# Router on unnormalised rows, norm root applied to the scores, and experts' tokens gathered from h four experts at a time

## What was changed

- The router's weights are multiplied by the norm's gain early (`router_g`), and the shift times the router is computed during attention (`router_shift`). The router then multiplies `h` itself, with four feature tiles side by side in 32-row strips of one bank, and the strips are summed by a matmul. The squares go through ones-column matmuls that leave one sum per token; its root's reciprocal scales the scores.
- The affinities' maxima, exp and sums are merged into fewer instructions, and the first max8 reads PSUM.
- `tok` is made from the seeded accumulators of h, scaled by the root's reciprocal; gain and shift are applied per feature (`pair_gain`) when a gathered tile leaves PSUM. The separate transposes of `x_in` are gone.
- Only experts 0 to 3 are picked first; their tokens are gathered in four pairs of feature tiles, the later two between the first expert's products. Experts 4 to 15 are gathered in groups of four within experts 1, 2 and 3.
- The second expert has five loads of its own ahead (`extra`), two of them in the new `once`; they follow the ring's third and fourth load. 12 x 16 - 17 = 175 loads are left that wait for a slot.

```diff
+        once = r4.take(2, SLOT)
...
-        extra = [gated[:, :, :].rearrange("p a c -> p (a c)"), squares_flat[:, 0:SLOT], squares_flat[:, SLOT:2 * SLOT]]
+        extra = [gated[:, :, :].rearrange("p a c -> p (a c)"), once[:, 0, :], once[:, 1, :],
+                 squares_flat[:, 0:SLOT], squares_flat[:, SLOT:2 * SLOT]]
         EXTRA = len(extra)
...
             for s in range(SLOTS, SLOTS + AHEAD):
                 first_load(s)
-            expert_load(extra[0], 0, 1, sem("extra_0"))
             for s in range(2, SLOTS):
                 wait_free(sp, FIRST["experts"] + s)
                 first_load(s)
-            sp.wait_ge(sem("sumsq_ready"), NORM["experts"])
-            for s in range(1, EXTRA):
-                expert_load(extra[s], s, 1, sem(f"extra_{s}"))
-            sp.wait_ge(sem("pe_mark"), PE_MARK["h_seeded"])
+                for b in ((0, 1, 2), (3, 4), (), ())[s - 2]:
+                    expert_load(extra[b], b, 1, sem("extra_in"))
+            sp.wait_ge(sem("h_seeded"), TT)
             sp.dma_start(gain_row, final_norm_g_2.partition_broadcast(P)).then_inc(sem("gain_row_in"), 16)
             for u in range(EXP_SLOTS):
                 reused_load(u)
...
+            pe.wait_ge(sem("router_in"), 16)
+            for k in range(KD):
+                last = mm(ps[:, 7, 0:EXPERTS], mod[:, 3 * KD + k, 0:1].to_broadcast([P, P]), router[:, k, :],
+                          start=(k == 0), stop=(k == KD - 1))
+            last.then_inc(sem("pe_mark"), 1)
...
                                       slot(n)[:, k * 512 + o * P:k * 512 + o * P + P], src[:, k, :],
                                       start=(k == 0), stop=(k == 3))
                     done(last)
-            square_product("w_out", 4, merged, bank0=4, halves="merged_ready")
-
-
-            sum_squares("experts", KD, T, 0)
-            for k in range(KD):
-                last = mm(ps[32 * (k // 4):32 * (k // 4) + 32, 2, (k % 4) * P:(k % 4) * P + P],
-                          mod[:, 5 * KD + k, 0:1].to_broadcast([P, 32]), ident, start=True, stop=True)
-            last.then_inc(sem("pe_mark"), 1)
-            pe.wait_ge(sem("router_in"), 16)
-            for t in range(TT):
-                for k in range(KD):
-                    if t == 0 and k % 2 == 0:
-                        pe.wait_ge(sem("modulated"), SHIFTED["experts"] + k // 2 + 1)
-                    last = mm(ps[:, 1, t * EXPERTS:(t + 1) * EXPERTS], x_in[:, k, t * P:t * P + P], router[:, k, :],
-                              start=(k == 0), stop=(k == KD - 1))
-            last.then_inc(sem("pe_mark"), 1)
...
-            for t in range(TT):
-                last = pe.transpose(ps[0:EXPERTS, 0, t * P:t * P + P], aff[:, t, :], ident)
-            last.then_inc(sem("pe_mark"), 1)
-            for k in range(2, KD):
-                last = rows(k)
-            last.then_inc(sem("pe_mark"), 1)
...
+            def routed(first):
+
+                for k in range(first, first + 4):
+                    g = 32 * (k % 4)
+                    if k % 2 == 0:
+                        pe.wait_ge(sem("h_updated"), 4 * 6 + k // 2 + 1 + (k == KD - 2))
+                    last = mm(ps[g:g + 32, 4, 0:T], router_g[:, k, :], h[:, k, :], start=(k < 4), stop=(k >= 4))
+                return last
+
+            def row_sums(square, first=False, stop=False):
+
+                for t in range(TT):
+                    last = mm(ps[:, 5 + t, 0:1], square[:, t * P:t * P + P], ones[:, 0:1], start=first, stop=stop)
+                return last
+
+            for j in range(4):
+                n = FIRST["w_out"] + j
+                wait_full(pe, n)
+                for o in range(2):
+                    for k in range(KD):
+                        if j == 0 and o == 0 and k % 4 == 0:
+                            pe.wait_ge(sem("merged_ready"), k // 4 + 1)
+                        last = mm(ps[:, 4 + j, o * T:o * T + T], slot(n)[:, k * 256 + o * P:k * 256 + o * P + P],
+                                  merged[:, k, :], start=(k == 0), stop=(k == KD - 1))
+                done(last)
+                if j == 2:
+                    pe.wait_ge(sem("mod_ready"), 4)
+                    routed(0)
+            pe.wait_ge(sem("h_updated"), 4 * 6 + 3)
+            pe.wait_ge(sem("squares_added"), 5)
+            row_sums(h_sq[:, 0, 0, :], first=True)
+            row_sums(h_sq[:, 0, 1, :])
+            routed(4).then_inc(sem("pe_mark"), 1)
+            for a in range(2):
+                pe.wait_ge(sem("squares_ready"), SQ_ALL + 4 + a)
+                last = row_sums(h_sq[:, 3, a, :], stop=(a == 1))
+            last.then_inc(sem("pe_mark"), 1)
+            pe.wait_ge(sem("route_taken"), 1)
+            for t in range(TT):
+                last = mm(ps[:, 7, t * EXPERTS:(t + 1) * EXPERTS], route[:, t * P:t * P + P], const("group_sum"),
+                          start=True, stop=True)
+            last.then_inc(sem("pe_mark"), 1)
+            seed(0, 0)
+            pe.wait_ge(sem("aff_ready"), 1)
+            for t in range(TT):
+                last = pe.transpose(ps[0:EXPERTS, 4, t * P:t * P + P], aff[:, t, :], ident)
+            last.then_inc(sem("pe_mark"), 1)
+            seed(0, 1).then_inc(sem("h_seeded"), 1)
             seed(1, 0)
-            seed(1, 1)
-            pe.wait_ge(sem("aff_taken"), 1)
-            seed(0, 0)
-            seed(0, 1).then_inc(sem("pe_mark"), 1)
+            seed(1, 1).then_inc(sem("h_seeded"), 1)
+            pe.wait_ge(sem("mod_taken"), 7)
+            for i in range(2):
+                for r in range(2):
+                    last = mm(ps[64 * r:64 * r + 64, 7, KD * i:KD * i + KD],
+                              ident.rearrange("p (c i) -> p i c", i=2)[:, i, :], gain_mod[:, 2:4, r:KD:2],
+                              start=True, stop=True)
+            last.then_inc(sem("pe_mark"), 1)
+            pe.wait_ge(sem("std_ready"), len(NORMS) + 1)
+            for k in range(KD):
+                last = mm(ps[32 * (k // 4):32 * (k // 4) + 32, 5, (k % 4) * P:(k % 4) * P + P],
+                          mod[:, 5 * KD + k, 0:1].to_broadcast([P, 32]), ident, start=True, stop=True)
+            last.then_inc(sem("pe_mark"), 1)
             pe.wait_ge(sem("slots_chosen"), 1)
-            pe.wait_ge(sem("rows_copied"), 1)
             for t in range(TT):
                 last = pe.transpose(ps[:, 6, t * EXPERTS:(t + 1) * EXPERTS], slot_t[0:EXPERTS, t * P:t * P + P],
                                     ident[0:EXPERTS, 0:EXPERTS])
             last.then_inc(sem("pe_mark"), 1)
-            pe.wait_ge(sem("pick_ready"), 1)
-
...
+            def gather(k, bank, column, first):
+
+                o = ps[:, bank, column:column + GROUP * CAP]
                 for t in range(TT):
                     w = tok[:, t, :].rearrange("p (j c i) -> p j i c", j=KD // 2, i=2)[:, k // 2, k % 2, :]
-                    last = mm(o, w, picks[:, t, first:first + n, :], start=(t == 0),
-                              stop=(t == TT - 1))
+                    last = mm(o, w, picks[:, t, first:first + GROUP, :], start=(t == 0), stop=(t == TT - 1))
                 return last
 
...
+            def gather_pair(j):
+
+                if j >= 2:
+                    pe.wait_ge(sem("x_exp_taken"), j - 1)
+                for k in (2 * j, 2 * j + 1):
+                    last = gather(k, 5 + j % 2, (k % 2) * P, 0)
+                last.then_inc(sem("x_exp_product"), 1)
+
+            def gather_group(g):
+
+                for k in range(KD):
+                    last = gather(k, 4 + k // 4, (k % 4) * P, GROUP * g)
+                    if k % 4 == 3:
+                        last.then_inc(sem("x_exp_product"), 1)
+
...
                                       start=(j == 0), stop=(j == 3))
                     done(last)
 
-                pe.wait_ge(sem("x_cur_ready"), more + (e + 1))
-                pe.wait_ge(sem("x_exp_taken"), 2 if early else 2 + KD)
+                if e == 0:
+                    gather_pair(0)
+                    gather_pair(1)
+                else:
+                    pe.wait_ge(sem("x_cur_ready"), more + e)
+                    pe.wait_ge(sem("x_exp_taken"), taken)
                 for m in range(2):
                     for j in range(4):
-                        product(m, j, x_cur)
+                        if e == 0 and m == 0:
+                            pe.wait_ge(sem("x_exp_taken"), j + 1)
+                        product(m, j, (lambda k: x_exp[:, k, 0:CAP]) if e == 0 else (lambda k: x_cur[:, k, :]))
+                        if e == 0 and m == 0 and j < 2:
+                            gather_pair(2 + j)
...
-            spread(0, 0)
-            expert(0, 0, take_first, early=True)
+            pe.wait_ge(sem("pick_ready"), 1)
+            pe.wait_ge(sem("rows_copied"), TT)
+            pe.wait_ge(sem("gate_rows_ready"), 1)
+            expert(0, 0, take_first, 0)
 
...
-            with pe.Fori(0, EXPERTS - 3) as i:
```

(157 more changed lines are left out.)

78 lines of the change are left out of this document (37 added, 41 removed).

## The computation

```python
def modulate(h, shift, scale):
    return h * (1 + scale) + shift

def expert_choice_moe(h, w_router, w_gate, w_up, w_down):
    b_, length, _ = h.shape
    cap = EC_CAPACITY_FACTOR * length // N_EXPERTS          # 2 * 256 // 16 = 32 tokens per expert
    aff = jax.nn.softmax((h @ w_router).astype(jnp.float32), axis=-1)
    gate, idx = lax.top_k(jnp.swapaxes(aff, 1, 2), cap)
    bidx = jnp.arange(b_)[:, None, None]
    xe = h[bidx, idx]
    hid = jax.nn.silu(jnp.einsum("becd,edf->becf", xe, w_gate)) * jnp.einsum("becd,edf->becf", xe, w_up)
    ye = jnp.einsum("becf,efd->becd", hid, w_down) * gate[..., None].astype(h.dtype)
    return jnp.zeros_like(h).at[bidx, idx].add(ye)
...
        x = x + g1 * y_x                                      # y_x ends with the product by w_out
        x = x + g2 * expert_choice_moe(modulate(rms_norm(x, norm2_g[l]), sh2, sc2),
                                       w_router[l], w_exp_gate[l], w_exp_up[l], w_exp_down[l])
...
    return rms_norm(x, final_norm_g)
```

## Baseline

| | before |
|---|---|
| median of 3 runs | 1936.4 us (1928.79 to 1936.89) |
| the profiled execution's own time | 1928.63 us |
| its span | 1926.8 us |
| mean granted TensorE clock, share of full speed | 0.942 |
| PE busy | 1735.9 us (90%) |
| DVE busy | 825.4 us (43%) |
| ACT busy | 670.7 us (35%) |
| HBM read | 425.11 MB |

### Profiler output for the unedited kernel

How to read it: one execution, slowest core, us unless ns; L and a number is a source line. 1 busy time by engine, 2 the same in 40 slices (tenths; PEclk the granted TensorE clock), 3 DMA queues, 4 the chain that set the end, 5 groups by cost and what they waited for, 6 DMA issues and landing times.

```text
span 1926.8 us, 28517 instructions
## 1 busy us (share of the span) xinstructions
PE 1735.9 (90%) x11814; PEld 1379.8 (72%) x11819; DVE 825.4 (43%) x1161; ACT 670.7 (35%) x957; POOL 10.7 (1%) x8
## 2 busy tenths in 40 slices
PE   6999999899999999999999999998998876666666
PEld 6999987899999999768999856786785321221212
DVE  4555697765565555134655504633423111111111
ACT  4444556644454443133444413325512211111111
POOL 0000010000000000000000000000000000000000
PEclk9999999899999999999999999999998978778777
DMA  9555456355546554534555552321185999999997
GB/s 302 193 174 188 161 176 197 119 188 194 176 153 197 177 190 139 163 121 134 194 190 180 161 166 66 110 88 65 66 314 233 421 422 422 422 422 422 422 422 315
DMA packets 198851, 427.08 MB, mean 222 GB/s; under 512 B 9139, under 2 KB 146661, under 8 KB 174212
## 3 DMA queue, kind: packets, MB, share of 16 engines
q1 hardware_dynamic: 198788, 426.18, 61.2%
HBM read 425.11 MB, written 1.05 MB: 221 GB/s over the span
## 4 chain that ended last, share of the span: by engine, by line
PE 77%; DMA 10%; DVE 5%; SPq 4%; ACT 3%; issue 1%; DVEq 0%; ACTq 0%
PE banks L596 14%; PE banks L597 14%; PE banks L598 14%; DMA ring<-in_w_exp_up 10%; PE banks L1157 6%; PE banks L946 4%; PE banks L922 3%; SPq L536 3%; PE banks L698 3%; PE banks L746 2%; PE banks L1071 1%; PE banks L927 1%; PE banks L623 1%; PE banks L790 1%; PE banks L1185 1%
## 5 line engine op out<-in xcount | busy, mean ns | idle before, releaser
L596 PE MATMUL banks<-x_split,w_split 128*128 128x256 f32 x1600 | 458.4, 286 | 19.4 <-DVE x_split L1745 9.8
L597 PE MATMUL banks<-x_split,w_split 128*128 128x256 f32 x1600 | 455.5, 285 | 0.0
L598 PE MATMUL banks<-x_split,w_split 128*128 128x256 f32 x1600 | 455.3, 285 | 0.0
L1728 DVE TENSOR_TENSOR w_split<-ring,w_split 128x1024 fp32r<-128x1024 f32 x288 | 346.7, 1225 | 248.5 <-ACT w_split L1261 248.1
L1261 ACT ACTIVATE w_split<-ring 128x1024 fp32r<-128x1024 f32 x288 | 296.1, 1051 | 200.3 <-PE banks L598 191.1
L596 PEld LDWEIGHTS banks<-x_split,w_split 128*128 128x128 f32 x1600 | 310.0, 194 | 23.1 <-issue 15.6
L597 PEld LDWEIGHTS banks<-x_split,w_split 128*128 128x128 f32 x1600 | 310.1, 194 | 0.1
L598 PEld LDWEIGHTS banks<-x_split,w_split 128*128 128x128 f32 x1600 | 309.9, 194 | 0.0
L596 PE MATMUL banks<-hid_split,w_split 128*128 128x256 f32 x704 | 199.6, 284 | 0.0
L597 PE MATMUL banks<-hid_split,w_split 128*128 128x256 f32 x704 | 199.2, 283 | 0.0
L598 PE MATMUL banks<-hid_split,w_split 128*128 128x256 f32 x704 | 199.2, 283 | 0.0
(11 more groups left out here) (339 smaller groups left out, 1824.1 us busy)
## 6 DMA issues: line engine op xcount, KB each, us to landing
ring<-in_ffn_w SPq DMA_DIRECT2D x132, 1024.0 KB, 5.3
ring<-in_w_exp_up SPq DMA_DIRECT2D x62, 1024.0 KB, 26.5
arena<-in_w_exp_down SPq DMA_DIRECT2D x49, 1024.0 KB, 25.5
arena<-in_w_exp_gate SPq DMA_DIRECT2D x42, 1024.0 KB, 24.6
ring<-in_w_mod SPq DMA_DIRECT2D x24, 1024.0 KB, 5.2
ring<-in_w_in SPq DMA_DIRECT2D x21, 1024.0 KB, 5.4
ring<-in_w_exp_gate SPq DMA_DIRECT2D x19, 1024.0 KB, 26.0
ring<-in_w_exp_down SPq DMA_DIRECT2D x15, 1024.0 KB, 23.7
```

Of the source, the lines that this page charges most:

```text
L596: mm(out_, hi, moving(0), start=start, stop=False, **kw)
L597: mm(out_, hi, moving(1), start=False, stop=False, **kw)
L598: return mm(out_, lo, moving(0), start=False, stop=stop, **kw)
L1728: ins = dve.tensor_tensor(half_part(n, o, 1), half_slot(n, o, columns), half_part(n, o, 0).bitcast(F32), ALU.subtract)
```

## Timing with the edit

Change in run time: -1.0%.

| | before | changed |
|---|---|---|
| median | 1933.72 us (1928.79 to 1936.89, 4 runs) | 1912.82 us (1912.52 to 1913.96, 4 runs) |
| ratio of the times, 95% interval | | 0.9899 (0.9884 to 0.9915) |
| profiled execution's own time | 1928.63 us | 1913.96 us |
| its span | 1926.8 us | 1912.2 us |
| mean granted TensorE clock | 0.942 | 0.944 |

The medians lie 20.9 us apart, the spans of the first pair of traces only 14.6 us: the profiled execution of the kernel before is the fastest of its runs, that of the changed kernel the slowest. A second pair of traces stands among the experiments.

What follows compares the result with a forecast made beforehand. Bound by weight loads: the end is the first free slot plus waiting loads at 422 GB/s plus a short tail. Gains of 15 and 5 us, less costs, were put at -18 to -20 us off 1936.4: 1917 us (1908 to 1927).

Steps and rivals of the forecast that it cites:

- doubt over the early experts: Expert 1, with own gathers and lowered clock, might free its sixth slot after expert 0's twelve loads: 0 to 4 us lost.
- term for the loads: In the queue of expert weight loads, two loads fewer wait for a slot: 2 x 2.49 = 5 us less.
- term for the chain: From the end of w_out to the first expert product: about 15.5 instead of 30.5 us, 15 us earlier.
- The later gathers cost nothing: Two more experts carry a gather, at no cost, since PE is busy 94.7 of 140 us while DMA is full.
- 1 to 2 us more ahead of the router: Extra matmuls during attention and w_out were estimated to cost 1 to 2 us.
- The danger that the forecast named: Early experts at half clock behind the emptier router stage starve loads over several experts, giving back all 20 us: 1940 us.

Runs made afterwards that it cites:

- second pair of traces: The kernel before and the changed kernel, each unaltered and profiled once more: 1934.34 us (one run) and 1912.35 us (4 runs).

## Looking back

### Why the prediction was right, and which of its terms were off

The prediction was a gain of some 18 to 20 us and a time of 1917 us (1908 to 1927). Measured: 1912.8 us, 20.9 us less than the 1933.7 us of the kernel before (ratio 0.9899, 0.9884 to 0.9915). The forecast's own terms, 15 and 5 us less against 1 to 2 and 0 to 4 us more, add up to 14 to 19 us less; the stated 18 to 20 left out the doubt over the early experts. That the stated gain comes near the measured one is in part luck: by the traces the term for the loads was about 2.5 us too large and the term for the chain about 1 us too small, and the doubt that was left out came true with 3.0 to 4.5 us. Of the 4.2 us that the time is off, 2.7 come from the start, 1936.4 us, where four runs have 1933.7.

- **Main cause: the first expert slot comes free 15 to 17 us earlier.** Right, and nearly in size. From the release of the third w_out slot to the first release of an expert slot it is 23.4 us in both traces of the changed kernel, and 38.4 and 40.2 us in those of the kernel before. In that stretch the kernel before left the DMA engines without a buffer for most of the time, at 176 GB/s, and the changed kernel runs them at 377 GB/s; from then on a fixed stream of 1 MB loads runs at 422 GB/s to the end, but for one shortage told below. With 15.1 us of idle VectorE work put into the changed kernel ahead of the selection, nothing else altered, it took 1931.3 us beside 1932.2 us before, and 494.4 us from the release of the third w_out slot to the end beside 494.7 and 499.7 us in the two traces of the kernel before. The Trainium skill, page "DMA: Bandwidth & Descriptors", section on measured bandwidth, has 425 GB/s for one core's 16 MB read, issued from GpSimd. The 422 GB/s of this trace's 1 MB loads, issued one behind another by SyncE, are near it.
- **What shortened it.** Forecast for the time from the end of the w_out product to the first expert's product: 17.3 us ahead of the selection to about 7, the selection's 5.3 us unchanged, the 7.9 us behind it to about 3. Measured: 6.2, 5.3 and 3.3 us, 14.8 in all instead of 30.5. The first is the router that works on h while the norm's root is found beside it, the last is picks for four experts only and part of the gathers before the first product; these shares are read from the timeline, and no run took one of the two steps alone. The forecast had 8 of the 32 gather matmuls ahead of that product, but two pairs of feature tiles are issued first, so it was 16, in 2.15 us. Gathering all pairs first made the kernel 2.0 us slower at the median, 1914.4 beside 1912.35 us, with runs from 1912.39 to 1916.51 us.
- **Two loads fewer, forecast at 5 us: mis-sized.** With three extra buffers instead of five the changed kernel took 1915.2 us, 2.4 us more, and 1.0 to 3.4 us more from the third w_out slot's release to the end; the kernel before with five took 1933.15 us, ratio 1.0003 (0.9992 to 1.0014), no gain at all. An extra buffer is not used again, so five of them leave 12 loads released by expert 0, the first, and 7 by expert 1 for the 50.9 us until expert 2 frees its first slot, and those 19 last 47.2 us. The DMA engines fell 3.0 to 4.5 us short of 422 GB/s there.
- **The forecast had that shortage as a doubt of 0 to 4 us, but on the wrong slot.** It asked whether expert 1 frees its sixth slot before the twelve loads that expert 0 released have landed. That slot is free in time (loads issued at 1485.07, with twelve loads lasting until 1485.5); expert 2's first slot is what comes late. With the groups of gathers one expert later, the twentieth load came 45.9 us after the first instead of 50.9, the shortage went to 0.1 us, and the median to 1910.75 us (1908.86 to 1913.24, which overlaps the changed kernel's runs, so the price of the shortage is not firm).
- **"The later gathers cost nothing, since PE is busy 94.7 of 140 us there": wrong for the first of them.** The 140 us lie from 1560 us on. Expert 1's gathers lie ahead of that, while few loads are waiting behind the products, and they took 4.0 us of matmuls and 1.5 us of ScalarE on the path to the release that came late. They are still the smaller evil: before, expert 1 gathered for twelve experts at once, with 11.0 us of matmuls. Given five extra buffers, that kernel fell 6.9 us short, and the changed kernel, idle time put in so that its first slot came free as late, 2.3 us.
- **1 to 2 us more ahead of the router: about 0.9.** In both pairs of traces the third w_out slot was released 0.2 us later (1432.25 against 1432.08, and 1432.93 against 1432.70), the last one after 8.00 instead of 7.24 us. That slot's release scatters by more than 0.2 us over all traces, so the 0.8 us are the firmer part.
- **The clock, not in the forecast as a gain.** The kernel before ran 1448 to 1456 us at a granted clock of 0.50 and 0.53, the low level (1.2 GHz), after a stretch in which matmuls were busy 5.0 of 8 us; the changed kernel dipped to 0.79 from 1440 to 1448 and had 1.00 from there to 1464, over its gathers and first products. It was not spared later on: inside the first expert, from 1464 to 1472 us, its clock was 0.67, where the kernel before had 1.00. The danger that the forecast named, early experts at half clock with loads that starve over several experts, did not come: over the 15 us from the first release the clock was 0.87, and the loads fell short around expert 2 alone. In the second trace of the kernel before the low clock lengthened the gathers from 4.04 to 5.57 us. The Trainium skill, page "TensorE: Matmul & The Clock Gate", section "What's actually happening", has it that the throttled state is the default and activity releases it. With the idle work put in, TensorE had no matmul from 1455 to 1470 us, and from 1460 to 1472 us the clock stood at 0.50, which agrees.

The sum over two traces of each: from the third w_out slot's release to the first release of an expert slot 39.3 to 23.4, which is 15.9 us; from there to the end 457.9 to 455.4, which is 2.5; 0.2 back ahead of it: 18.2 us. The medians have 19.2 and 20.9 us. The other 1 to 3 us are not tied to a row: the kernel before scatters over 1928.76 to 1937.10 us in 19 runs, and two traces can't tell its mean.

### What to carry to other kernels

Where a stage is a stream of loads at full rate behind a chain that idles the DMA engines, read the end as the first release of a buffer plus the stream: a microsecond off the chain is a microsecond off the end. That holds only as long as the engines do idle ahead of that release: here 22.4 us of their time went unused before and 2.5 us is left, so by this count a chain shorter by more than that has nothing left to win there; no run tried it. Buffers that are filled once take loads out of the queue but release nothing, so count which consumer frees the load that is needed when the queue runs out, here the first slot of the third expert. Small work is free only where enough loads are already queued to outlast it, and a share of busy time from a later window doesn't say that for an earlier one.

### What was unexpected

- The time ahead of the change varies more than some effects that were sought. The third w_out slot was released between 1429.92 and 1436.44 us in nine traces, though the code ahead of it is all but the same. Counting from that release takes this scatter out, but not all of it: from there to the end the changed kernel took 480.0 and 477.6 us in its two traces and the kernel before 494.7 and 499.7 us, so an effect of 1 to 3 us needs more than one trace of each.
- The kernel before scattered over 8 us (1928.76 to 1937.10), the changed kernel over 1.7 us in eight runs (1912.25 to 1913.96). That is not shown to come from the shorter chain: with three extra buffers, with the groups one expert later and with all pairs gathered first, the chain was as short or nearly so, and four runs of each scattered over 3.1, 4.4 and 4.1 us. In the kernel before, the slower of its two traces has the wait for the first expert slot and the tail longer, both at a lower clock; what sets the scatter was not tried.
- With TensorE idle the fall costs later work: 16 gather matmuls took 3.72 us behind the idle stretch, at the low level of 1.2 GHz, and 2.15 us without it.
